# Hybrid decoder block on eight cores: weights laid out in long runs, the first loads in another order, and DMA transposes in place of TensorE's

### What is the reference?

```python
D_MODEL, BATCH, SEQ, D_FF = 1024, 16, 2048, 2816
# float32 inputs; w_in is (1024, 6424), w_up (1024, 5632), w_down (2816, 1024)
h = rmsnorm(x, norm_mix)
proj = h @ w_in                    # retention q k v g, NSA q and K/V pairs, gates
y_a = retention(rq, rk, rv, rg, ret_gn_g) @ w_ret_o      # 4 heads, chunks of 128
y_b = nsa(nq, kcr, vcr, ksl, vsl, kwn, vwn, ngate, ...) @ w_nsa_o
merged = jax.nn.sigmoid(ga) * y_a + jax.nn.sigmoid(gb) * y_b
x = x + merged @ w_out
a, b = jnp.split(rmsnorm(x, norm_ffn) @ w_up, 2, axis=-1)
ac = conv_b + sum(conv_w[i] * a_pad[:, i:i + S] for i in range(3))
x = x + (jax.nn.gelu(ac) * b) @ w_down
return rmsnorm(x, norm_final)
```

### What does the change do?

The host lays every weight out so that each partition's elements of one block are one contiguous run, and the loads follow that layout. In pass A, GpSimd issues the loads of the q and k blocks only after the second block of rows has been squared and the gains and identity have landed, and the rest after the fourth; the q and k projections of the two first tiles are moved behind the transposes of both. From tile 2 on in pass A, and for all tiles in pass F, the TensorE transposes and ScalarE copies are replaced by a DMA transpose ("turn") from xn straight into hT, issued on SyncE's queue; the store of hT to scratch then waits for it. In pass F the PSUM bank of the transposes becomes an eighth bank of the matmuls.

```diff
+SEC = {}
+_at = 0
+for _name, _cols in (("q", 512), ("k", 512), ("v0", 512), ("v1", 512), ("g0", 512), ("g1", 512), ("kvA", 512), ("kvB", 280),
+                     ("ga0", 512), ("ga1", 512), ("nq", 512), ("gb", 1024)):
+    SEC[_name] = (_at, _cols)
+    _at += 8 * _cols
...
-        self.w_in = self.din("w_in", [D, N_IN])
-        self.w_up = self.din("w_up", [D, 2 * DFF])
+        self.w_in = self.din("w_in", [128, 8 * N_IN])
+        self.w_up = self.din("w_up", [DFF, 2048])
...
-        wr = self.AR[:].rearrange("p (k n) -> p k n", k=8)
-        wkv = self.sb("wkv", [128, 8, 792], BF16)
-        wga = self.sb("wga", [128, 8, D], BF16)
-        wro = self.sb("wro", [128, 8, D], BF16)
+        wr = self.AR[:].rearrange("p (i k n) -> p i k n", i=6, k=8)
+        wkv = [self.sb("wkvA", [128, 8, 512], BF16), self.sb("wkvB", [128, 8, 280], BF16)]
+        wga = self.sb("wga", [128, 2, 8, 512], BF16)
+        wro = self.sb("wro", [128, 2, 8, 512], BF16)
...
-            out = [("tr", t, 0), ("tr", t, 1)]
+            how = "tr" if t < 2 else "turn"
+            out = [(how, t, 0), (how, t, 1)]
             out += [("q", t, 0), ("k", t, 0), ("q", t, 1), ("k", t, 1)]
             out += [("v", t, 0, 0), ("v", t, 0, 1), ("zt", t, 0), ("g", t, 0, 0), ("g", t, 0, 1)]
...
-            order += [("xn", t, 0), ("xn", t, 1)] + halves[t][0:6]
+            order += [("xn", t, 0), ("xn", t, 1)] + halves[t][0:2]
+        order += [("q", t, hh) for t in range(2) for hh in range(2)]
+        order += [("k", t, hh) for t in range(2) for hh in range(2)]
         for half in halves:
             order += half[6:9] + half[11:14]
...
             def h_ready(t):
-                pe.wait_ge(s_ta, tr_act[ti[("tr", t, 1)]])
+                if t < 2:
+                    pe.wait_ge(s_ta, tr_act[ti[("tr", t, 1)]])
+                else:
+                    pe.wait_ge(s_turn[t % 2], 32 * (t // 2))
...
                     act.wait_ge(s_tr, ti[lab])
-                    if t >= 2:
-                        act.wait_ge(s_gen, gi[("ga", t - 2, 3)])
-                        act.wait_ge(s_h[b], 16 * (t // 2))
                     eng.copy(out=hTs[b][:, :, sub * 128:(sub + 1) * 128], in_=psb[:].rearrange("p (k j) -> p k j", k=8)).then_inc(s_ta, 1)
...
-            wi = self.w_in.rearrange("(k p) n -> p k n", p=128)
-            wo = self.w_ret_o.rearrange("(k p) n -> p k n", p=128)
-            wu = self.w_up.rearrange("(k p) (h f c) -> k h p f c", p=128, h=2, c=128)
-            us = self.wup_scr.rearrange("f p (h k c) -> k h p f c", h=2, k=8)
-            for i in range(6):
-                self.load(pool, i, wr[:, :, i * 512:(i + 1) * 512], wi[:, :, i * 512:(i + 1) * 512])
+
+            def section(name):
+
+                at, cols = SEC[name]
+                return self.w_in[:, at:at + 8 * cols]
+
+            us = self.wup_scr.rearrange("f p n -> (f p) n")
+            names = ("q", "k", "v0", "v1", "g0", "g1")
             for lab in order:
                 kind, t = lab[0], lab[1]
                 if kind == "sq":
@@ -737,39 +751,40 @@
...
+                    if k in (1, 3):
+                        pool.wait_ge(s_const, 32)
+                        for i in (range(0, 2) if k == 1 else range(2, 6)):
+                            self.load(pool, i, self.AR[:, i * 4096:(i + 1) * 4096], section(names[i]))
                     if k == 3:
-                        for i, (c0, c1) in enumerate(((0, 512), (512, 792))):
-                            self.load(pool, 6 + i, wkv[:, :, c0:c1], wi[:, :, O_KCR + c0:O_KCR + c1])
+                        for i, name in enumerate(("kvA", "kvB")):
+                            self.load(pool, 6 + i, wkv[i][:].rearrange("p k n -> p (k n)"), section(name))
                         for i in range(2):
-                            self.load(pool, 8 + i, wga[:, :, i * 512:(i + 1) * 512], wi[:, :, O_GA + i * 512:O_GA + (i + 1) * 512])
+                            self.load(pool, 8 + i, wga[:, i, :, :].rearrange("p k n -> p (k n)"), section(("ga0", "ga1")[i]))
                         for i in range(2):
-                            self.load(pool, 10 + i, wro[:, :, i * 512:(i + 1) * 512], wo[:, :, i * 512:(i + 1) * 512])
+                            self.load(pool, 10 + i, wro[:, i, :, :].rearrange("p k n -> p (k n)"), self.w_ret_o[:, i * 4096:(i + 1) * 4096])
 
                     if 2 <= t < 10:
                         kc, h = t - 2, lab[2]
-                        self.load(pool, 12 + 3 * kc + h, us[kc, h], wu[kc, h])
+                        rows = slice((2 * kc + h) * 176, (2 * kc + h + 1) * 176)
+                        self.load(pool, 12 + 3 * kc + h, us[rows, :], self.w_up[rows, :])
                         if h == 1:
                             rows = slice(kc * 352, (kc + 1) * 352)
                             self.load(pool, 14 + 3 * kc, self.wdn_scr[rows, :], self.w_down[rows, :])
 
                     if (t, lab[2]) == (10, 0):
                         for k in range(2):
-                            for nch in range(2):
-                                self.load(pool, self.w_c + 2 * k + nch, w2[k][:, nch, :], self.w2[k][nch * 128:(nch + 1) * 128, :])
...
-            for k in range(2):
-                eng.dma_start(out=b1[k][:], in_=self.b1[k]).then_inc(s_c2, 16)
-                eng.dma_start(out=posf[k][:], in_=self.posT[k]).then_inc(s_c2, 16)
...
+                elif kind == "turn":
+                    sub = lab[2]
+                    sp.wait_ge(s_xn, 2 * t + sub + 1)
+                    sp.wait_ge(s_gen, gi[("ga", t - 2, 3)])
+                    sp.wait_ge(s_h[b], 16 * (t // 2))
+                    eng.dma_start_transpose(out=hTs[b][:, :, sub * 128:(sub + 1) * 128], in_=xn[sub][:]).then_inc(s_turn[b], 16)
+                elif (kind == "tr" and lab[2] == 1) or (kind == "q" and t >= 2 and lab[2] == 1):
+                    if t < 2:
+                        sp.wait_ge(s_ta, tr_act[ti[lab]])
+                    else:
+                        sp.wait_ge(s_turn[b], 32 * (t // 2))
                     eng.dma_start(out=self.hT_scr[:, :, ts], in_=hTs[b][:]).then_inc(s_h[b], 16)
                 elif kind == "key" and lab[2] == 1:
                     sp.wait_ge(s_ga, gen_act[gi[lab]])
...
+                elif lab == ("zt", 1, 1):
+                    for k in range(2):
+                        eng.dma_start(out=b1[k][:], in_=self.b1[k]).then_inc(s_c2, 16)
+                        eng.dma_start(out=posf[k][:], in_=self.posT[k]).then_inc(s_c2, 16)
...
     def pass_f(self):
         nc = self.nc
-        ident, psb, banks = self.ident, self.psb, self.banks
+        banks = self.banks + [self.bank8]
         xt, xn, ss, junk = self.xt, self.xn, self.ss, self.junk
         mhalf = self.mhalf
...
-        order = [("sq", 0, 0), ("sq", 0, 1), ("xn", 0, 0), ("tr", 0, 0), ("xn", 0, 1), ("tr", 0, 1)]
+        order = [("sq", 0, 0), ("sq", 0, 1), ("xn", 0, 0), ("turn", 0, 0), ("xn", 0, 1), ("turn", 0, 1)]
...
+                    order.append(("turn", t + 1, (fc - 18) // 2))
                 order.append(("conv", t, fc))
                 if fc:
                     order.append(("glu", t, fc - 1))
             order.append(("glu", t, NFC - 1))
-            order.append(("down", t, 0, 0))
-            if more:
-                order.append(("tr", t + 1, 0))
-            order.append(("down", t, 0, 1))
-            if more:
-                order.append(("tr", t + 1, 1))
-            order += [("down", t, 1, 0), ("down", t, 1, 1)]
+            order += [("down", t, sub, half) for sub in range(2) for half in range(2)]
         order += [("fsq", NTL - 1, 0), ("fsq", NTL - 1, 1), ("fin", NTL - 1, 0), ("fin", NTL - 1, 1)]
 
         bank_of, n = {}, 0
@@ -1632,7 +1652,6 @@
         xi = ordinals(order, "conv")
         li = ordinals(order, "glu")
         wi = ordinals(order, "down")
...
-                if kind == "tr":
-                    sub = lab[2]
-                    k = 2 * t + sub
-                    pe.wait_ge(s_xn, k + 1)
-                    pe.wait_ge(s_psb, ti[lab] - 1)
-                    for kc in range(8):
-                        ins = eng.transpose(out=psb[:, kc * 128:(kc + 1) * 128], in_=xn[k % 3][:, kc * 128:(kc + 1) * 128], identity=ident[:])
-                    ins.then_inc(s_tr, 1)
-                elif kind == "up":
+                if kind == "up":
                     fc = lab[2]
                     pa = bank(("a", t, fc))
                     pe.wait_ge(self.s_wf[fc], 16)
-                    pe.wait_ge(s_psb, ti[("tr", t, 1)])
+                    pe.wait_ge(s_turn[t % 2], 32 * (t // 2 + 1))
                     for kc in range(8):
                         ins = eng.matmul(pa[:, 2:2 + TT], lhsT=wup[fc][:, 0, kc, :], rhs=hTs[t % 2][:, kc, :], start=(kc == 0), stop=(kc == 7))
...
+            def turn(t, sub):
+
+                k = 2 * t + sub
+                sp.wait_ge(s_xn, k + 1)
+                if t >= 2:
+                    sp.wait_ge(s_b, ui[("up", t - 2, NFC - 1)])
```

(112 more changed lines are left out.)

12 lines of the change are left out of this document (5 added, 7 removed).

### Where does the old version spend its time?

How to read it: one execution, slowest core, us unless ns; L and a number is a source line. 1 busy time by engine, 2 the same in 40 slices (tenths; PEclk the granted TensorE clock), 3 DMA queues, 4 the chain that set the end, 5 groups by cost and what they waited for, 6 DMA issues and landing times. The chain is left out here.

```text
span 2517.3 us, 61379 instructions; the slowest of 8 cores (2507.8 to 2517.3 us)
## 1 busy us (share of the span) xinstructions
PE 2392.8 (95%) x21248; PEld 1765.2 (70%) x21248; DVE 1408.7 (56%) x3173; ACT 1355.9 (54%) x3180; POOL 382.6 (15%) x541
## 2 busy tenths in 40 slices
PE   5799999999998799999999996999999999999998
PEld 3577877778777566766667664777777777777776
DVE  1344545545443666576676662566666666655555
ACT  2344545445442676777777773455555545444444
POOL 2111212212011122222223231000000000000000
PEclk8899999999999899999999998999999999999999
DMA  9886685786416622323222235411110000010000
GB/s 166 123 115 106 86 130 84 101 107 99 106 40 153 195 61 84 96 86 102 61 67 80 69 94 159 145 34 35 46 57 35 35 35 35 35 35 35 34 35 35
DMA packets 227743, 203.47 MB, mean 81 GB/s; under 512 B 133712, under 2 KB 195280, under 8 KB 226416
## 3 DMA queue, kind: packets, MB, share of 16 engines
q1 hardware_dynamic: 153632, 161.66, 22.1%
q0 software_dynamic: 73808, 37.87, 14.2%
HBM read 180.71 MB, written 82.35 MB: 104 GB/s over the span
## 5 line engine op out<-in xcount | busy, mean ns | idle before, releaser
L1313 ACT ACTIVATE s_pe<-psf 128x512 bf16<-128x512 f32 x824 | 440.5, 603 | 149.1 <-PE psf L1236 91.6
L1686 PE MATMUL psf<-s_wdn,s_uT 128*128 128x512 bf16 x1408 | 311.4, 379 | 0.0
L1686 PEld LDWEIGHTS psf<-s_wdn,s_uT 128*128 128x128 bf16 x1408 | 136.5, 98 | 155.6
L431 PE MATMUL psf<-s_AR,s_hTA 128*128 128x512 bf16 x1024 | 233.3, 379 | 0.0
L1759 DVE SCALAR_TENSOR_TENSOR s_t<-psf,s_cw,s_t 128x256 f32<-128x256 f32 x352 | 169.5, 481 | 92.8 <-ACT s_t L1717 88.8
L1724 ACT ACTIVATE s_ge<-s_t,s_cb 128x256 f32<-128x256 f32 x352 | 178.7, 508 | 54.5 <-DVE s_t L1760 52.6
L1674 PE MATMUL psf<-s_hTF,s_AR 128*128 128x256 bf16 x1536 | 199.9, 273 | 1.2 <-ACT s_hTF L1703 1.2
L1678 PE MATMUL psf<-s_hTF,s_AR 128*128 128x256 bf16 x1536 | 199.9, 273 | 0.0
L1760 DVE SCALAR_TENSOR_TENSOR s_t<-psf,s_cw,s_t 128x256 f32<-128x256 f32 x352 | 170.2, 484 | 38.2 <-DVE s_t L1759 1.8
L1714 ACT COPY psf<-s_halo 128x2 f32<-128x2 f32 x308 | 50.1, 163 | 260.9 <-PE psf L1674 258.6
L1772 DVE TENSOR_TENSOR s_xt<-s_xt,psf 128x512 f32<-128x512 f32 x64 | 44.0, 688 | 239.1 <-PE psf L1686 239.1
(11 more groups left out here) (177 smaller groups left out, 4536.8 us busy)
## 6 DMA issues: line engine op xcount, KB each, us to landing
s_xt<-x SPq DMA_DIRECT2D x64, 512.0 KB, 5.6
x_scr<-s_xt SPq DMA_DIRECT2D x32, 512.0 KB, 4.1
s_xt<-x_scr SPq DMA_DIRECT2D x32, 512.0 KB, 5.4
out<-s_osb SPq DMA_DIRECT2D x32, 512.0 KB, 2.9
wup_scr<-w_up POOLq DMA_DIRECT2D x16, 704.0 KB, 20.2
hT_scr<-s_hTA SPq DMA_DIRECT2D x16, 512.0 KB, 14.5
ma_scr<-s_maT SPq DMA_DIRECT2D x16, 512.0 KB, 14.7
s_hTB<-hT_scr SPq DMA_DIRECT2D x32, 256.0 KB, 4.0
```

The source lines that it names most:

```text
L431: ins = eng.matmul(bank[:, :], lhsT=hTs[b][:, kc, cs], rhs=wr[:, kc, col:col + 512], start=(kc == 0), stop=(kc == 7))
L1313: eng.activation(out=pe_[(p - 1) % 7][:], in_=scb[(p - 1) % 3][:, :], func=AF.Exp, scale=0.125).then_inc(s_exp, 1)
L1686: ins = eng.matmul(pd[:, :], lhsT=uT[:, fc, sub * 128:(sub + 1) * 128], rhs=wdn[:, fc, half * 512:(half + 1) * 512], start=(fc == 0), stop ...
```

### What were the times without the change?

| | |
|---|---|
| time, two runs | 2521.0 and 2628.81 us, median 2574.91 us |
| the profiled execution | 2518.84 us, span 2517.3 us on its slowest core |
| spans of the eight cores | 2507.8 to 2517.3 us |
| granted TensorE clock, mean of a core | 0.983 to 0.986 |
| busy share of the span | TensorE 95%, VectorE 56%, ScalarE 54%, GpSimd 15% |
| stages (slowest core) | pass A from 0 to about 825 us, pass B to about 1670 us, pass F to 2517.3 us |

### What happened to the run time?

The kernel now needs 3.2% more time.

The changed kernel takes 2598.7 us (median of 11 runs) against 2519.5 us before (median of 10). The ratio is 1.032, with an interval of 1.030 to 1.035. It is slower by 3.2%, where 1.5% faster was forecast. Its profiled execution took 2599.1 us, with a span of 2597.5 us.

A forecast was written before the change was run, and what follows sets the result against it. TensorE, busy in 95% of the span, was taken to bound the kernel. Gains of 27 us (transposes) and 14 us (start of pass A), less 4 us (start of pass F), made 37 us: from 2519 to 2482 us, range 2452 to 2508.

The forecast's parts named there:

- The step that failed: Passes A and F: taking 60 sets of eight transposes off TensorE saves 0.45 us each, 27 us.
- way to the other side: Pass A: DMA transposes land late, 14 tiles wait 8 us each, 112 us added, about 2590 us; slower by over 2%: 0.08.
- some 11 us of cover: Pass A: TensorE's other work between a tile's second xn and its first q, estimated from the order of work.
- Pass F's term: Pass F: 32 sets of transposes removed from TensorE at 0.45 us a set, part of the 27 us.
- the 4 us forecast: Start of pass F: a DMA transpose lands later than a copy, lengthening the 17.1 us wait for xn; 4 us lost.
- The start's term: Start of pass A: long runs cut packet cost, first x rows no longer compete with weights; 14 of 38 idle us regained.

### Why was the prediction wrong?

**What it said.** The sum was 27 us gained by taking 60 sets of eight transposes off TensorE, 14 us at the start of pass A, 4 us lost at the start of pass F: 2482 us. It named the opposite, DMA transposes that land late beside the casts and a time of 2590 us, and gave slower by over 2% a chance of 0.08. The kernel took 2598.7 us, against 2519.5 us before.

**The main cause.** In pass A, GpSimd's casts of the weights of later passes are in flight when SyncE issues the DMA transposes of the next tile's rows. The transposes then get through about when the casts end: the pair of issues of a tile takes 11 to 14 us in most tiles, up to 15.7, instead of 2.65 us, and TensorE waits 90.1 us in 11 tiles for rows that TensorE itself transposed before in 0.45 us a set of eight. Behind each wait it works at the lower clock for a while, which costs another 21 us. With the same casts issued after the tile's transposes, every issue took 1.25 to 1.45 us, the waits were gone, and the kernel took 2491 us, 0.9% less than before the change. With TensorE's transposes put back in pass A alone it took 2494.9 us.

**The step that failed** is the first: the sum took TensorE's 0.45 us a set as saved and let the DMA transposes of the steady tiles land in time, free of charge. The trace of before held the evidence (KB each, median us to landing):

```profile
hT_scr<-s_hTA SPq DMA_DIRECT2D x16, 512.0 KB, 14.5
s_hTB<-hT_scr SPq DMA_DIRECT2D x32, 256.0 KB, 4.0
k_scr<-s_kst SPq DMA_DIRECT2D x16, 256.0 KB, 11.9
```

In pass A a 512 KB store on the same queue took 14.5 us to land and a 256 KB store of keys 11.9 us, while 256 KB loads in pass B took 4.0 us. The prediction quoted the 14.5 us itself, but only in its way to the other side; it is more than the some 11 us of cover that it had estimated. The cover was shorter still: in one tile of the changed kernel the second block of rows is normalized at 449.4 us, and TensorE runs out of other work at 456.2 us, 6.8 us later. A transfer that used to be off the path (a store) said what one on the path would meet.

**The size of the way to the other side** was nearly right: forecast 14 tiles of 8 us, 112 us with the clock; measured 11 tiles of 8.2 us, and pass A's steady part (all behind the first matmul on w_ret_o) 99.7 us longer. Of these 99.7 us, 90.1 are waits, and TensorE's saved transposes, 28 sets of 0.45 us, take 12.6 off. Nearly all of the other 22 can be read behind the waits: a tile's q and k projections take 8.9 to 9.7 us after each of the 11 waits and 7.4 us in the three tiles without one, 20.8 us in all; in one tile the granted clock is 0.51 over the first 3.7 us behind the wait. So waits and clock come to 111 us, against the 112 forecast. With the casts moved behind the transposes and the waits gone, the slowest core's mean clock went from 0.969 back to 0.982 (0.983 before the change). What was wrong was the chance given to this way.

**Pass F's term held.** The prediction took TensorE's 0.45 us a set as saved there too. Pass F's steady part fell from 942.3 to 928.6 us, 13.7 us for 30 sets of transposes, 0.46 us a set as forecast. No casts run there, and each transpose lands in 3.1 us with 19.5 us of cover, from the second block's normalization (done at 1708.9 us in the first tile) to the next tile's first matmul (1728.4 us). At its start TensorE waits 24.7 us instead of 17.1, 7.6 us against the 4 us forecast; from the first matmul of pass B to the first up projection the net loss is 3.8 us.

**The start's term was somewhat too big**: the forecast of 14 us met 9.6 us up to the first matmul on w_ret_o (10.2 and 11.0 us in the two kernels with the casts moved and with TensorE's transposes back in pass A, whose start is the same). The first blocks of weights landed in 23.6 us instead of 38.4, and the wait for the gate weights fell from 10.8 to 2.9 us; but a wait of 6.8 us for ScalarE's eviction of the keys came in, and the first transpose came only 1.4 us sooner (12.3 instead of 13.7 us). How much is the long runs' and how much the order's was not tried apart.

**And with the casts out of the way**, issued behind the transposes, the forecast of 2482 us was still not reached: 2491 us. The start gave 10.2 us instead of 14, and pass A's steady part took 691.4 us, 4.2 less than before instead of 12.6, with a wait of 6.1 us for an eviction in one tile.

**How the casts hold up the transposes.** In the changed kernel, one tile's transposes are issued at 450.5 us and the last of its casts lands at 461.9 us. Between 450.5 and 456 us the queues moved (packets, MB, share of 16 engines; q0 is GpSimd's, q1 SyncE's):

```profile
q0 software_dynamic: 47, 0.70, 111.8%
q1 hardware_dynamic: 32, 0.02, 1.2%
```

and in the last 2 us before the transposes had landed, with the casts over:

```profile
q1 hardware_dynamic: 1725, 0.44, 101.7%
```

A packet of the casts is some 15 KB there and one of SyncE's queue under 1 KB, so packet for packet SyncE's gets 3% of the bytes. The Trainium skill, "DMA: Bandwidth & Descriptors", section "Queues, rings and completion order", says that a DMA engine takes turns between its queues by whole packets; these counts, and 836 against 887 packets in 3 us with w_up's casts in short pieces, agree. Turn-taking is not all of it. In the same tile SyncE's queue moved no packet at all from 448 to 453 us, though a store of keys was issued on it at 448.0 us, while GpSimd's moved 48; with no cast in flight, the packets of such a store began some 1.2 us after its issue (765.8 us). What holds them back at first stays open. And with w_up's and w_down's casts both in short pieces the transposes did land before the casts ended, but the casts then lasted some 36 us, TensorE waited 138.4 us, and the kernel took 2641.7 us. With the transposes issued ahead of everything else on SyncE, straight into the casts, they took 21.8 us to land (median), and the kernel 2646 us.

### What carries over to other kernels?

Before a transpose (or any step) is moved from the bounding engine to a DMA, look up how long transfers of that queue take to land in that very stretch, not how long they take elsewhere, and set it against the work that covers it, counted from the last producer to the first consumer. Bulk transfers that nobody waits for, such as casts of later weights, can be moved: started just after the transfer that is on the path has landed, they cost nothing here, and started just before it they cost 107 us. Issuing the critical transfer sooner does not help while the bulk is ahead of it or beside it.

### What did the runs show of the hardware?

A DMA transpose of 128x1024 bf16 from SBUF to SBUF takes 1.25 us of its queue and lands in 3.1 us when GpSimd's queue is idle (pass F), and in 3.2 to 4.8 us right behind SyncE's own stores. Beside casts issued by GpSimd the same instruction held SyncE's queue for up to 12.9 us, and up to 23 us when it was issued right among them. The effect goes both ways: w_down's casts landed in 15.7 us (median) with the transposes issued some 5 us later, and in 25.0 us with transposes started at the same time. A wait of 8.5 us on TensorE was followed by 3.7 us at a granted clock of 0.51, in which 16 matmuls took 3.57 us instead of 1.91. It is not special to transposes either: with TensorE's transposes in pass A and the casts where they were, the 256 KB stores of the keys took 17.1 us to land, and 2.7 us with the casts moved behind the DMA transposes. What is issued beside the moved casts pays instead: there the 512 KB store of hT took 23.9 us to land, against 4.8 us in the changed kernel, and TensorE waited for none of it.
